# Grouped-query attention and the last stage of an encoder layer: from two blocks to one

**Profile.** How to read it: one execution, slowest core, us unless ns; L and a number is a source line. 1 busy time by engine, 2 the same in 40 slices (tenths; PEclk the granted TensorE clock), 3 DMA queues, 4 the chain that set the end, 5 groups by cost and what they waited for, 6 DMA issues and landing times. The chain is left out here.

```text
span 3864.4 us, 56958 instructions
## 1 busy us (share of the span) xinstructions
PE 3680.7 (95%) x20128; PEld 3322.4 (86%) x20128; DVE 2261.6 (59%) x4277; ACT 2033.9 (53%) x4141; POOL 1240.1 (32%) x966
## 2 busy tenths in 40 slices
PE   8999999999999999969989999999999999999698
PEld 8999999999977777747789999999999777777477
DVE  5233335626558888857652333346266688888575
ACT  5233334722258878756552333347222588788664
POOL 0000011003237776745400000110032477777454
PEclk9999999999999999989989999999999999999899
DMA  4455455248731111036443444352387311110364
GB/s 152 137 141 154 131 146 195 82 113 224 201 86 33 31 34 35 21 112 196 137 156 123 126 143 130 122 195 85 112 229 197 82 34 31 36 33 21 119 190 142
DMA packets 560476, 450.77 MB, mean 117 GB/s; under 512 B 179040, under 2 KB 518464, under 8 KB 557120
## 3 DMA queue, kind: packets, MB, share of 16 engines
q1 hardware_dynamic: 559904, 446.07, 38.8%
q10 hardware_dynamic: 288, 1.05, 0.1%
HBM read 301.25 MB, written 136.32 MB: 113 GB/s over the span
## 5 line engine op out<-in xcount | busy, mean ns | idle before, releaser
L779 PE MATMUL pj_acc<-h_hi,pj_whi 128*128 128x384 f32 x2976 | 1034.3, 348 | 4.6 <-DVE h_lo L1211 4.6
L779 PE MATMUL pj_acc<-h_hi,pj_wlo 128*128 128x384 f32 x2976 | 998.3, 335 | 0.0
L779 PE MATMUL pj_acc<-h_lo,pj_whi 128*128 128x384 f32 x2976 | 998.1, 335 | 0.0
L1804 POOL TENSOR_TENSOR ga_plo<-ga_prob,ga_phi 128x512 fp32r<-128x512 f32 (+1 forms) x594 | 767.0, 1303 | 431.1 <-ACT ga_prob L1746 412.0
L1826 DVE TENSOR_REDUCE pl_mx<-ga_ps_x 128x1 f32<-128x512 f32 (+1 forms) x760 | 511.7, 680 | 142.5 <-PE ga_ps_x L1687 130.1
L779 PEld LDWEIGHTS pj_acc<-h_hi,pj_whi 128*128 128x128 f32 x2976 | 561.0, 189 | 11.5 <-DVE h_lo L1211 5.1
L1744 ACT ACTIVATE ga_phi<-ga_ps_s 128x512 fp32r<-128x512 f32 (+1 forms) x792 | 469.5, 593 | 187.7 <-PE ga_ps_s L1704 181.6
L779 PEld LDWEIGHTS pj_acc<-h_lo,pj_whi 128*128 128x128 f32 x2976 | 561.2, 189 | 6.7
L779 PEld LDWEIGHTS pj_acc<-h_hi,pj_wlo 128*128 128x128 f32 x2976 | 560.1, 188 | 0.0
L1746 ACT ACTIVATE ga_prob<-ga_ps_s 128x512 f32<-128x512 f32 (+1 forms) x792 | 465.5, 588 | 16.6 <-DVE ga_plo L1804 14.1
L1496 POOL TENSOR_TENSOR rq_sw<-rq_sw,rq_trig 128x384 f32<-128x384 f32 x48 | 52.1, 1086 | 1242.5 <-DMA rq_sw<-pj_ring 1242.5
(11 more groups left out here) (231 smaller groups left out, 6578.8 us busy)
## 6 DMA issues: line engine op xcount, KB each, us to landing
pj_w<-in_w_in SPq DMA_DIRECT2D x62, 512.0 KB, 3.7
dl_kv<-dil_kv SPq DMA_DIRECT2D x108, 256.0 KB, 2.9
ml_qk<-mqk SPq DMA_DIRECT2D x72, 384.0 KB, 3.5
proj<-pj_ring SPq DMA_DIRECT2D x132, 192.0 KB, 2.9
fi_z<-proj SPq DMA_DIRECT2D x36, 640.0 KB
rq_trig<-in_trig SPq DMA_DIRECT2D x48, 384.0 KB, 4.0
gqk<-rq_parts SPq DMA_DIRECT2D x48, 384.0 KB, 3.5
ml_kv<-tokmaj SPq DMA_DIRECT2D x72, 256.0 KB, 4.2
```

The source lines that it names most:

```text
L779: mm = pe.matmul(acc[s % 2][:, 0:CHUNK], wt[u][:, t, :], ht[:, t, tok], start=(t == 0 and i == 0), stop=(t == KT - 1 and i == 2))
L1804: vector.tensor_tensor(p_lo[r][:, 0:w], prob[f % 2][:, 0:w], p_hi[r][:, 0:w].bitcast(F32), ALU.subtract).then_inc(sem, 1)
```

**Starting point.**

| what | value |
| --- | --- |
| time, median of 3 runs | 3871.25 us (3865.63 to 3874.64) |
| the profiled execution: its own time, its span | 3866.22 us, 3864.4 us |
| granted TensorE clock, mean | 0.984 |
| busy: PE, PEld, DVE, ACT, POOL | 95%, 86%, 59%, 53%, 32% |
| 1250 to 1550 us (attention of layer 0): PE, DVE, ACT, POOL busy | 293.7, 253.1, 243.9, 217.5 us of 300 |
| 1665.0 to 1704.1 us (last stage of layer 0 begins): PE busy, granted clock | 3.65 us of 39.1, 0.58 |
| 1760 to 1900 us (last stage of layer 0): PE busy, granted clock | 131.5 us of 140, 1.00 |
| heads of tile 0 of layer 0, first to last instruction on DVE | 1695.63 to 1700.46 us |
| last stage of layer 1, laps of the chain (stores of `fi_xo` issued) | 3730.39, 3755.95, 3781.39, 3805.89 us |

**Reference program.**

```python
def gqa_mixer(q, k, v, z, q_norm, k_norm, cos, sin):
    ...
    def attend(qblk):
        s = jnp.einsum('bkgqd,bksd->bkgqs', qblk, kh)
        p = jax.nn.softmax(s, axis=-1)
        return jnp.einsum('bkgqs,bksd->bkgqd', p, vh)
    ...
    return from_heads(o) * jax.nn.silu(z)

def mixer_layer(...):
    ...
    h = jax.nn.sigmoid(to_heads(o, MLSTM_HEADS)) * (h_fwd + h_bwd)
    hn = h * lax.rsqrt(jnp.mean(h * h, axis=-1, keepdims=True) + NORM_EPS)
    a = from_heads(hn) * out_gain.astype(F32) * jax.nn.silu(z)
    ...
    alpha = jax.nn.softmax(jnp.stack(lses, axis=0), axis=0)
    c = from_heads(outs * alpha) * jax.nn.silu(z)
    mixed = jnp.concatenate([a, b, c], axis=-1)
    return jnp.matmul(mixed, w_out)

for l in range(DEPTH):
    h = rms_norm(x, norm_pre[l])
    y = mixer_layer(h, ...)
    x = x + rms_norm(y, norm_post[l])
```

**Modification.** The two blocks become one, and `finish` no longer has a block of its own: it returns, for each engine, the functions that do its work, and `attend_gqa` calls them. Loads of tiles 0 to 2 (except the attention's own output, `gq`, which has its own DMA and semaphore now) are issued after half of the attention's items, into space of keys and values that only the first half uses. The gates of tiles 0 and 1 are made in single steps at chosen key tiles, and the heads of tile 0 are normalised, turned, gated and split between key tiles 378 and 393 of 396. After the last key tile each engine goes to the slots of the last stage; there is no common barrier between the two. PSUM banks are given so that the first output tile uses those of the scores, the turned heads those of the maxima, and the second output tile those of the attention's outputs. The buffers are laid out anew for that. The bodies of the last stage's functions are otherwise as before. The core of the diff:

```diff
+def finish_buffers(k, ctx):
+    b["z"] = [sbuf(k, ctx, f"fi_z{v}", [P, NZ + 2, P]) for v in range(3)]
+    b["hm"] = [sbuf(k, ctx, "fi_hm0", [P, 2, MH, HD])]
+    b["eo"] = sbuf(k, ctx, "fi_eo", [P, MH, HD])
+    b["m_hi"] = [sbuf(k, ctx, "fi_mhi0", [P, KT, P], F32R)]
+    b["mix"] = sbuf(k, ctx, "fi_mix", [P, KT, P])
...
+def finish(k, L, ident, cols, w_hi, w_lo, buffers, banks, past_gqo):
...
+    NLOAD = 2 + NG
...
+        def load_gq(c):
+            v, tok = c % NV, at(c * P, P)
+            past_gqo(sp, c)
+            past(sp, gqz_ok, c - NV + 1)
+            sp.dma_start(gq[v][:], k.a["gqo"].rearrange("(c h) d t -> (h d) c t", h=2)[:, :, tok]).then_inc(gq_in[v], DMA)
...
+        def load_gains(part):
+            if part == 0:
+                sp.dma_start(mgain[:], k.a["gain_mlstm"][at(L)].rearrange("a p c -> p (a c)")).then_inc(const_in, DMA)
+            else:
+                sp.dma_start(gpost[:], k.a["gain_post"][at(L), :].partition_broadcast(P)).then_inc(const_in, DMA)
...
+            if exists(c + 4):
+                loads(c + 4)
+                load_gq(c + 4)
+        return loads, load_gq, load_gains, load_x, slot
...
+        def add_directions(c):
+            v = c % NV
+            pool.wait_ge(loaded[v], loaded_value(c))
+            nc.gpsimd.tensor_tensor(hm[v][:, 0], hm[v][:, 0], hm[v][:, 1], ALU.add).then_inc(hs_ok, 1)
+        def gate(c, part=0, parts=1):
+            v, cs = c % NV, slice(part * NZ // parts, (part + 1) * NZ // parts)
+            past(pool, sig_ok, c + 1)
+            ins = nc.gpsimd.tensor_tensor(z[v][:, cs], z[v][:, cs], e[c % 2][:, cs], ALU.mult)
+            if part == parts - 1:
+                ins.then_inc(z_ok, 1)
...
+        def log_part(c, steps=(0, 1, 2)):
+            t, v = e[c % 2], c % NV
+            st = Steps(act, sig_chain, number(c) * 2 + steps[0])
+            if 0 in steps:
...
+    return sync, gpsimd, scalar, vector, tensor
...
+def attend_gqa(k, L, lead, ident, cols, zeros, w_hi, w_lo):
...
+        with ExitStack() as room:
+            buffers = finish_buffers(k, room)
...
+        with ExitStack() as room:
+            y0 = psum(k, room, "fi_ps_y0", [P, D_MODEL])
+            fi_o, fi_h, fi_d = psum(k, room, "fi_ps_o", [P, 512]), psum(k, room, "fi_ps_h", [P, 4, P]), psum(k, room, "fi_ps_d", [P, 4, P])
+            banks = [y0, psum(k, room, "fi_ps_y1", [P, D_MODEL])], fi_o, fi_h, fi_d
         ps_s = [psum(k, ctx, f"ga_ps_s{r}", [P, QC]) for r in range(2)]
         ps_x = [psum(k, ctx, f"ga_ps_x{r}", [P, QC]) for r in range(2)]
+        ps_m = psum(k, ctx, "ga_ps_m", [P, QC])
         ps_o = [psum(k, ctx, f"ga_ps_o{r}", [P, QC]) for r in range(3)]
-        ps_m = psum(k, ctx, "ga_ps_m", [P, QC])
...
+        HALF = FIRST[NI // 2]
+        LOGS = {HALF + 34: (0, 0), HALF + 42: (0, 1), HALF + 50: (0, 2), HALF + 68: (1, 0), HALF + 76: (1, 1), HALF + 91: (1, 2)}
+        LOG_SIGMOIDS, SIGMOIDS = {HALF + 54: 0, HALF + 96: 1}, {HALF + 60: 0, HALF + 101: 1}
+        ADDED, GATED = {HALF + 57: 0, HALF + 105: 1}, {HALF + 69: (0, 0), HALF + 73: (0, 1), HALF + 117: (1, 0), HALF + 121: (1, 1)}
+        TURNED_AT = NTILE - 18
+        def past_gqo(engine, c):
+            o = ITEMS.index((GQ_HEADS - 1, NQC, True) if c < NTP else (GQ_HEADS - 1, (c - NTP) // 4, False))
+            engine.wait_ge(stored[bank(o)], stored_from(bank(o), len([j for j in range(o + 1) if bank(j) == bank(o)])))
+        sync, gpsimd, scalar, vector, tensor = finish(k, L, ident, cols, w_hi, w_lo, buffers, banks, past_gqo)
...
             for o in range(NI):
+                if o == NI // 2 + 1:
+                    past(sp, pv_done, NTILE, HALF)
+                    for c in range(3):
+                        loads(c)
+                    load_gains(0)
+                if o == NI - 1:
+                    load_gq(0)
...
+            past(sp, pv_done, NTILE, NTILE)
+            load_gq(1)
+            load_x(0)
+            load_gains(1)
+            loads(3)
+            load_gq(2)
+            load_x(1)
             store(NI - 1)
-            sp.wait_ge(wlo_ok, (L + 1) * WEIGHTS)
+            load_gq(3)
             for u in range(3):
                 sp.wait_ge(stored[u], stored_from(u, len([o for o in range(NI) if bank(o) == u])))
+            for c in range(NT + 1):
+                slot(c)
...
+                if f == TURNED_AT:
+                    past(pe, max_read, NMAX, NMAX)
+                    turn_o(0)
+                if f == TURNED_AT + 7:
+                    past(pe, row_ok, NI, NI)
+                    turn_heads(0)
             weigh(NTILE - 2)
             weigh(NTILE - 1)
+            past(pe, exped, NTILE, NTILE)
+            past(pe, wlo_ok, WEIGHTS, WEIGHTS)
+            slot(0)
+            past(pe, o_ok, NI, NI)
+            for c in range(1, NT + 1):
+                slot(c)
...
+                if f in LOGS:
+                    c, step = LOGS[f]
+                    log_part(c, (step,))
+                if f in SIGMOIDS:
+                    sigmoid(SIGMOIDS[f])
+                if f == TURNED_AT + 3:
+                    head_scales(0)
+                if f == TURNED_AT + 13:
+                    high_part(0)
+            log_part(2)
+            sigmoid(2)
+            for c in range(NT + 1):
+                slot(c)
...
+                if f in ADDED:
+                    add_directions(ADDED[f])
+                if f in GATED:
+                    c, part = GATED[f]
+                    gate(c, part, 2)
+                if f == TURNED_AT + 9:
+                    past(pool, row_done, NI, NI)
+                    mix_gq(0)
+            for c in range(NT + 1):
+                slot(c)
...
+                if f in LOG_SIGMOIDS:
+                    log_sigmoid(LOG_SIGMOIDS[f])
+                if f == TURNED_AT + 1:
+                    steps = squares(0)
+                if f == TURNED_AT + 5:
+                    past(dve, row_done, NI, NI)
+                    normalise(0, steps)
+                if f == TURNED_AT + 11:
+                    gate_mixed(0, steps)
+                if f == TURNED_AT + 15:
+                    low_part(0)
+            log_sigmoid(2)
...
-                attend_gqa(k, L, lead, cols, zeros, w_hi, w_lo)
-                finish(k, L, ident, cols, w_hi, w_lo)
+                attend_gqa(k, L, lead, ident, cols, zeros, w_hi, w_lo)
```

More of the change, by code:

```diff
@@ L1520, in project @@
     return lead
-def attend_gqa(k, L, lead, cols, zeros, w_hi, w_lo):
+NZ = 8
+def finish_buffers(k, ctx):
+    b = {}
+    b["z"] = [sbuf(k, ctx, f"fi_z{v}", [P, NZ + 2, P]) for v in range(3)]
[3 more added lines that the diff above has]
+    b["mix"] = sbuf(k, ctx, "fi_mix", [P, KT, P])
+    b["od"] = sbuf(k, ctx, "fi_od", [P, NG, 2, HD])
+    b["e"] = pair(k, ctx, "fi_e", [P, NZ + 2, P])
+    b["hm"] += [sbuf(k, ctx, f"fi_hm{v}", [P, 2, MH, HD]) for v in (1, 2)]
+    b["dl"] = [sbuf(k, ctx, f"fi_dl{v}", [P, NG, 2, HD + 1]) for v in range(3)]
+    b["gq"] = [sbuf(k, ctx, "fi_gq0", [P, 3, P])]
+    b["hsq"] = sbuf(k, ctx, "fi_hsq", [P, MH, HD])
+    b["hst"] = sbuf(k, ctx, "fi_hst", [P, 3, MH])
+    b["al"] = sbuf(k, ctx, "fi_al", [P, 2, 2, NG])
+    b["am"] = sbuf(k, ctx, "fi_am", [P, 2, 2])
+    b["mgain"] = sbuf(k, ctx, "fi_mgain", [P, 2])
+    b["yst"] = sbuf(k, ctx, "fi_yst", [P, 4])
+    sbuf(k, ctx, "fi_pad0", [P, 304])
+    b["m_hi"].append(sbuf(k, ctx, "fi_mhi1", [P, KT, P], F32R))
+    m_lo1 = sbuf(k, ctx, "fi_mlo1", [P, KT, P], F32R)
+    b["z"].append(sbuf(k, ctx, "fi_z3", [P, NZ + 2, P]))
+    b["hm"].append(sbuf(k, ctx, "fi_hm3", [P, 2, MH, HD]))
+    b["gq"] += [sbuf(k, ctx, f"fi_gq{v}", [P, 3, P]) for v in (1, 2, 3)]
+    b["x"] = pair(k, ctx, "fi_x", [P, D_MODEL])
+    b["gpost"] = sbuf(k, ctx, "fi_gpost", [P, D_MODEL])
+    b["dl"].append(sbuf(k, ctx, "fi_dl3", [P, NG, 2, HD + 1]))
+    sbuf(k, ctx, "fi_pad1", [P, 754])
+    b["m_lo"] = [sbuf(k, ctx, "fi_mlo0", [P, KT, P], F32R), m_lo1]
+    b["y"] = sbuf(k, ctx, "fi_y", [P, D_MODEL])
+    b["xo"] = pair(k, ctx, "fi_xo", [P, D_MODEL])
+    return b
@@ new lines, in finish, with number, past, loaded_value @@
+def finish(k, L, ident, cols, w_hi, w_lo, buffers, banks, past_gqo):
+    nc = k.nc
+    NV = 4
+    z, gq, hm, dl, e, x, xo, m_hi, m_lo, od, eo, hsq, hst, al, am, mix, y, yst, mgain, gpost = (buffers[n] for n in (
+        "z", "gq", "hm", "dl", "e", "x", "xo", "m_hi", "m_lo", "od", "eo", "hsq", "hst", "al", "am", "mix", "y", "yst",
+        "mgain", "gpost"))
+    ps_y, ps_o, ps_h, ps_d = banks
+    const_in = k.sem("consts_in")
+    loaded = [k.sem(f"fi_loaded{v}") for v in range(NV)]
+    gq_in = [k.sem(f"fi_gq_in{v}") for v in range(NV)]
+    x_in = [k.sem(f"fi_x_in{u}") for u in range(2)]
+    stored = [k.sem(f"stored{u}") for u in range(2)]
+    (sig_chain, ln_ok, logsig_ok, sig_ok, z_ok, o_ok, hs_ok, hss_ok, hrs_a, hrs_ok, lse_ok, ea_ok,
+     hn_ok, gqz_ok, turned, mix_ok, hi_ok, lo_ok, y_done, ys_ok, yr_ok, yn_ok, x_ok, chain) = (
+        k.sem("fi_" + s) for s in (
```

(237 more changed lines are left out.)

259 lines of the change are left out of this document (2 added, 257 removed).

**Effect.** The kernel now needs 1.4% less time.

| what | before | changed kernel |
| --- | --- | --- |
| time, median | 3868.44 us (4 runs, 3863.16 to 3874.64) | 3813.30 us (4 runs, 3812.57 to 3816.38) |
| ratio, 95% interval | | 0.9861 (0.9849 to 0.9873) |
| profiled execution: its time, its span | 3866.22 us, 3864.4 us | 3816.38 us, 3814.6 us |

A forecast was written before the change was run, and what follows sets the result against it. It took TensorE's nearly empty stretch between attention and last stage, about 77 us in both layers, as the time at stake. Terms: -67 + 18 - 4 = -53 us, rounded to -51, giving 3820 us, range 3799 to 3838.

The forecast's parts named there:

- The main cause: Between attention and last stage: TensorE nearly empty, about 77 us in both layers; preparing tile 0 beside the attention removes 67 us.
- What stays of the wait: Inside tile 0 of the last stage: tile 1's heads come near 11 us, leaving some 5 us idle in each layer.
- What the attention pays: In the attention: 16 inserted pieces at 0.4 us, 6 to 7 us, plus 3 us at the tail; 9 us a layer.
- The reason given for the tail: At the attention's tail: ScalarE sets the pace there, so inserted work costs 3 us more a layer.
- The clock: First output matmuls after the gap: low granted clock, 0.63 us instead of 0.39 us each; about nine steps cost roughly 2 us.
- The last stage: Last stage's lap of loads, 25.4 us for two tiles: loses one DMA issue of 0.47 us, giving about 2 us a layer.
- The way in which it could have ended slower: In the attention: inserted pieces stall it fully and stalls repeat through in-order loops beyond 67 us, giving 3885 us; slower 0.03.

**Why the prediction was right.**

- **The main cause.** It was said that TensorE stands nearly empty between the attention and the last stage, 37.8 and 35.3 us in the two layers, and that preparing tile 0 beside the attention lets it go straight on. It does: the stretch from the last attention matmul to the first output matmul fell from 38.2 to 0.36 us in layer 0 and from 35.65 to 0.37 us in layer 1, 73 us in all, and that, less some 18 us that the attention pays for it, is what made the kernel 55.1 us faster. These rows of the kernel before, layer 0, divide the stretch:

```profile
1670.52 0.45 SPq L1650 DMA_DIRECT2D gqo<-ga_o  x1
...
1673.29 0.38 SPq L1960 DMA_DIRECT2D fi_z<-proj  x1
...
1680.57 1.27 ACT L2029 ACTIVATE fi_e<-fi_z 128x1280 f32<-128x1280 f32 x1 [15.88 <-DMA fi_dl<-dil_out]
```

  From the end of the last attention matmul (1666.3 us) the division and the store take 7.0 us up to the first load's issue, the loads 7.3 us up to ScalarE's start, and the preparation 23.5 us up to the first output matmul (1704.09 us). With one program and early loads, but all preparation after the attention, the stretch was 21.3 us and the kernel took 3833.0 us; with early loads and the preparation in place, but every engine made to wait until the attention's last output had landed, it was 7.5 us and 3831.6 us. With all of it the kernel takes 3813.3 us, with none of it 3868.4 us. So both the preparation and the missing barrier are needed. The early loads' share of 7.3 us is read from the rows alone, as no run was made without them. The savings of the two kernels in between (37 us and some 39 us, against 3870.2 us of the kernel before on the same chip) can't be added, because both hold the early loads and the new place of one load in the last stage, which would count twice.
- **What stays of the wait.** It was said that VectorE first has to end the attention's last division and the log-sigmoid of tile 2 and can hand over tile 1's heads near 11 us after the attention's end, so that TensorE idles about 5 us inside tile 0. The heads were turned 10.8 us after the last attention matmul, and the wait was 4.70 us (4.71 us in layer 1). Part of it may not be VectorE's own work: in the middle of that chain an operation on 128x6 elements took 1.56 us beside a GpSimd operation of 2.34 us, where a similar one on 128x6 just before took 0.15 us.
- **What the attention pays.** 9 us a layer were foreseen: 6 to 7 for the gates of tiles 0 and 1, put between the key tiles in 16 pieces at 0.4 us of lost time each, and 3 at the tail, the last 18 key tiles, where the heads of tile 0 are made. The attention grew by 10.3 and 7.9 us between its ends; from key tile to key tile the gates cost 5.3 us (0.33 us for each of the 16 pieces) and the heads in the tail 3.3 us in each layer. With the heads made behind the attention instead, the tail lost nothing. The size is right; the rest, 1.5 us more in layer 0 and 0.8 us less in layer 1, lies in the first six key tiles, where nothing was changed.
- **The reason given for the tail** was that ScalarE sets the pace there. For the larger part this was wrong: 2.4 of the 3.3 us are lost at key tiles 386 and 387, and the wait there, 2.2 us, comes from VectorE. Whether ScalarE's pace makes the remaining 1 us is not shown.

```profile
1657.16 3.78 POOL L2211 TENSOR_TENSOR ga_plo<-ga_prob,ga_phi 128x512 fp32r<-128x512 f32 x3 [1.71 <-ACT ga_prob L2139]
...
1659.76 2.77 DVE L1767 TENSOR_TENSOR fi_od<-fi_dl,fi_al 128x192 f32<-128x192 f32 x2
...
1660.91 1.41 POOL L2224 TENSOR_TENSOR w_out_lo<-ga_wraw,w_out_hi 128x512 fp32r<-128x512 f32 x1
...
1662.28 1.38 POOL L2211 TENSOR_TENSOR ga_plo<-ga_prob,ga_phi 128x512 fp32r<-128x512 f32 x1
1662.45 1.48 DVE L1770 TENSOR_TENSOR fi_hm<-fi_eo,fi_hst 128x256 f32<-128x256 f32 x1
...
1663.86 0.68 DVE L2211 TENSOR_TENSOR ga_plo<-ga_prob,ga_phi 128x512 fp32r<-128x512 f32 x1
...
1664.57 0.60 ACT L2139 ACTIVATE ga_prob<-ga_ps_s 128x512 f32<-128x512 f32 x1 [1.97 <-DVE ga_plo L2211]
```

  These rows are of the changed kernel's timeline, key tiles 383 to 386. The same pair of multiplications that takes 0.63 us and the one that takes 0.42 us while GpSimd is idle take 2.77 and 1.48 us here, beside three GpSimd operations, and the low part of the attention's probabilities queues behind them on VectorE; ScalarE and then TensorE wait for it. The Trainium skill, page SBUF — State Buffer, section Who interferes with whom, says that a VectorE instruction with two SBUF inputs contends with a GpSimd instruction that reads SBUF and that the one that comes later blocks; these rows agree, in that each stretched operation ends within 0.3 us of a GpSimd operation's end.
- **The clock: the term that was wrong.** It counted roughly 2 us a layer that the matmuls after the gap had lost at a low granted clock, and booked them as gained. Most of it was not gained. The wait of 4.70 us inside tile 0 is enough: the granted clock is 1.00 up to its end and 0.57 in the 4 us after it.

```profile
1686.00:1691.00 5.00, 0.30 (x2) 0.12 (x2) 4.23 (x12) 1.80 (x4) 3.02 (x2) 1.00 1.08 328
1691.00:1695.00 4.00, 4.00 (x14) 3.23 (x15) 1.07 (x3) 3.84 (x4) 0.00 (x0) 0.57 0.63 222
```

  (The third number from the right is the granted clock; 0.5 is 1.2 of 2.4 GHz.) Eight matmuls start 0.43 us apart there instead of 0.23 us. All in all the low clock costs 1.7 us in layer 0 and 1.3 us in layer 1, where it was 2.1 and 2.0 us before: some 1 us of the 4 was gained, and the rest of the loss has only moved. The Trainium skill, page TensorE: Matmul & The Clock Gate, section What's actually happening, has the idle state at 1.2 GHz and activity as what releases it, and the rows agree.
- **The last stage: right mechanism, entered too small.** One DMA issue fewer in the lap of loads was priced at 0.47 us per two tiles and entered as 2 us a layer; but 18 tiles are nine laps, and nine times 0.47 us is 4.2 us. Changing the place of that one load back made the last stage 4.7 and 4.8 us longer, 0.5 us a lap, and moving it alone in the old kernel made the stage 4.1 and 3.5 us shorter and the kernel 5.6 us faster in the medians. So the price of a lap was about right and the product was not.
- **The sum.** The terms add up to -53 us, which were entered as -51, from 3871.25 to 3820 us; it became -55.1 us and 3813.3 us. In the two profiled executions the stretches that the change touches give -53.2 us. That this meets the forecast so closely is in part luck: the clock term promised about 3 us too much and the last stage 3 to 4 us too little.

The way in which it could have ended slower, each inserted piece stalling the attention fully and the stalls repeating, did not occur: the key tiles lose 8.7 us a layer in all, and between the inserted pieces the distance to the old kernel stays constant within 0.3 us.

**What to carry to other kernels.**

Where a block ends with a store and the next begins with loads and a chain of small operations, read the whole empty stretch of the bottleneck engine as one chain, and cut it in both places: early loads and no barrier, but no preparation, left 21.3 us of 38; early loads and preparation, but the barrier, left 7.5 us; and only all of it left 0.4 us. The price of work put beside a stage in which TensorE is busy 98% of the time is small if the pieces are short and far apart (5.3 us for the gates of two tiles), and it is worth looking at what the first engine in the new order still has to finish, since the remaining wait of 4.7 us begins with the old stage's last division and is followed by a low clock. Work on VectorE that meets GpSimd's is priced by its time in such company, not by its time alone. In a stage paced by a lap of loads, issue first what the lap waits for, and give a load that is needed later its own semaphore.

**What the runs showed of the hardware.**

- Two VectorE multiplications of 128x192 took 2.77 us beside GpSimd operations and 0.63 us without: the first for tile 0, in the attention's tail, the second for tile 1 in the same kernel and for tile 0 in the kernel that makes all preparation after the attention.
- A wait of TensorE of 4.7 us was followed by 4 us at a granted clock of 0.57; one of 6.8 us, in the kernel in which every engine waits for the attention's last output, by 0.53 over 3.5 us.
- The load of `gq`, issued ahead of the three dilated loads, made the issues from the store to the last of these take 6.1 us on average instead of 4.5 us (6.0 instead of 4.6 us in the old kernel), though its own issue took 0.4 us.
- Code that no kernel here changed, the projection of layer 0, ended and gave way to the attention's first key tile between 1101.2 and 1106.1 us in seven traces. An account of the difference between two profiled executions has this scatter of 5 us in it, and stage lengths are the better measure than single times.
